# Five state places, paced norm rows, paired chunks and a third pre-computed pair of side gates in a two-layer hybrid step on eight cores

**Trace summary.** One profiled execution on the slowest core, in us unless ns is written; L12 is line 12 of the kernel. 1 busy time (PEld: TensorE's weight loads), 2 busy tenths in 40 slices (PEclk: granted clock), 3 DMA queues, 4 the chain that ended last, 5 costly groups with the idle time before them and its releaser, 6 DMA issues.

```text
span 4802.3 us, 89030 instructions; the slowest of 8 cores (4787.4 to 4802.3 us)
## 1 busy us (share of the span) xinstructions
PE 4541.7 (95%) x31248; PEld 2867.5 (60%) x31248; DVE 2619.6 (55%) x5356; ACT 1596.5 (33%) x3270; POOL 906.3 (19%) x1358
## 2 busy tenths in 40 slices
PE   1799899999999999999999989999999999999999
PEld 0354455666655776767655445556665567777776
DVE  1456656665546455454665566566654654646363
ACT  1234433332215222222243353333322432222222
POOL 1121200000100333333103111000010014141404
PEclk9899999999999999999999999999999999999999
DMA  9876833346684988889775655333478359494948
GB/s 197 140 127 117 199 65 61 63 75 149 113 207 82 150 134 139 137 136 143 166 186 101 111 135 119 64 56 70 99 148 202 94 92 148 76 152 73 153 74 125
DMA packets 266306, 585.56 MB, mean 122 GB/s; under 512 B 43792, under 2 KB 137488, under 8 KB 265616
## 3 DMA queue, kind: packets, MB, share of 16 engines
q0 software_dynamic: 176000, 459.35, 57.6%
q1 hardware_dynamic: 89872, 120.52, 8.0%
HBM read 818.05 MB, written 129.76 MB: 197 GB/s over the span
## 4 chain that ended last, share of the span: by engine, by line
PE 86%; DMA 5%; DVE 5%; issue 2%; ACT 1%; another core or an unknown queue 1%; POOL 0%; SPq 0%; DVEq 0%; ACTq 0%; POOLq 0%
PE psum L1294 37%; PE psum L1100 17%; PE psum L825 13%; PE psum L1095 5%; PE psum L881 4%; DVE arena L1719 3%; PE psum L964 1%; PE psum L1126 1%; DMA arena<-wm 1%; PE psum L1138 1%; DVE arena L1725 1%; DMA arena<-xin 1%; ACT arena L1305 1%; PE psum L811 1%; PE psum L1018 1%
## 5 line engine op out<-in xcount | busy, mean ns | idle before, releaser
L1294 PE MATMUL psum<-arena 128*128 128x320 f16 x13216 | 1806.4, 299 | 6.3 <-DVE arena L1719 2.2
L1294 PEld LDWEIGHTS psum<-arena 128*128 128x128 f16 x13216 | 1286.2, 98 | 526.8 <-issue 30.5
L1719 DVE TENSOR_TENSOR arena<-arena 128x1024 f16<-128x1024 f16 (+11 forms) x2105 | 1066.8, 526 | 270.0 <-ACT arena L1305 97.7
L1100 PE MATMUL psum<-arena 128*128 128x320 f16 x6720 | 1013.4, 300 | 10.3 <-DVE arena L1719 10.0
L1725 DVE SCALAR_TENSOR_TENSOR arena<-psum,arena 128x320 f32<-128x320 f32 (+3 forms) x924 | 452.1, 501 | 918.0 <-ACT arena L1305 521.5
L1100 PEld LDWEIGHTS psum<-arena 128*128 128x128 f16 x6720 | 638.8, 98 | 307.2 <-issue 66.6
L1305 ACT ACTIVATE arena<-psum,arena 128x512 bf16<-128x512 f32 (+4 forms) x928 | 489.6, 557 | 945.1 <-PE psum L1294 567.6
L1305 ACT ACTIVATE arena<-psum 128x320 f32<-128x320 f32 (+6 forms) x846 | 396.9, 472 | 1026.4 <-PE psum L1294 457.0
L1305 ACT ACTIVATE arena<-arena 128x320 f16<-128x320 f32 (+8 forms) x902 | 496.8, 569 | 642.5 <-DVE arena L1719 298.6
L825 PE MATMUL psum<-arena 128*128 128x512 f16 (+1 forms) x3648 | 679.0, 348 | 3.2 <-ACT arena L1305 2.4
L825 PEld LDWEIGHTS psum<-arena 128*128 128x128 f16 x3648 | 360.3, 100 | 315.0 <-issue 17.2
(11 more groups left out here) (98 smaller groups left out, 1936.2 us busy)
## 6 DMA issues: line engine op xcount, KB each, us to landing
arena<-w POOLq DMA_DIRECT2D x256, 512.0 KB, 8.3
arena<-wm POOLq DMA_DIRECT2D x192, 512.0 KB, 8.6
arena<-wg POOLq DMA_DIRECT2D x128, 512.0 KB, 5.6
y<-arena POOLq DMA_DIRECT2D x256, 160.0 KB, 8.9
xs<-arena POOLq DMA_DIRECT2D x192, 160.0 KB, 9.4
arena<-xin SPq DMA_DIRECT2D x32, 640.0 KB, 32.6
arena<-xs SPq DMA_DIRECT2D x32, 640.0 KB, 22.7
arena<-dftA POOLq DMA_DIRECT2D x32, 512.0 KB, 7.5
```

The source lines that it names most:

```text
L1100: ins = pe.matmul(o[:, 0:SUBS], lhsT=wt(kc), rhs=rhs(kc), start=first and kc == 0, stop=kc == 7, skip_group_check=True)
L1294: ins = pe.matmul(o[:, 0:SUBS], lhsT=wt(kc), rhs=rhs(kc), start=first and kc == 0, stop=kc == 7, skip_group_check=True)
L1719: dve.tensor_tensor(out=o, in0=a, in1=b, op=op).then_inc(vc.sem, vc.tick(*keys))
```

**Timings so far.**

| what | value |
|---|---|
| time, median of 3 | 4809.29 us (lowest 4806.73) |
| the profiled execution: its own time, its span | 4803.8 us, 4802.3 us |
| spans of the eight cores | 4787.4 to 4802.3 us |
| PE busy | 4541.7 us, 95% |
| DVE busy, ACT busy, POOL busy | 55%, 33%, 19% |
| chain that ended last: PE, DMA, DVE, issue | 86%, 5%, 5%, 2% |

**Reference program.**

```python
def _layer(x, cond, lw, h0, lat):
    ...
    mod = (jax.nn.silu(cond) @ w_mod + b_mod)[:, None, :]  # (b or 1, 1, 6D)
    sh1, sc1, g1, sh2, sc2, g2 = jnp.split(mod, 6, axis=-1)
    h = _rms(x) * (1 + sc1) + sh1
    proj = h @ w_in
    q, k, v, f_in, xbc, z, dt_raw, uv, gate_logits = jnp.split(
        proj, np.cumsum(IN_SPLITS)[:-1].tolist(), axis=-1)
    ...
    # A: grouped-query attention with QK-norm
    o_att = _attend(q_use.reshape(b, L, ATT_KV_HEADS, ATT_GROUP, HEAD_DIM), keys, vals)
    # B: Fourier mixing
    o_fnet = _fourier(f_in)
    # C: bidirectional Mamba-2 SSD (forward and backward chunked scans)
    o_ssm, s_fin = _mamba(xbc, z, dt_raw, conv_w, conv_b, a_log, dt_bias, d_skip, ssm_g, h0)
    # D: chunked gMLP spatial gating
    o_gmlp = _gmlp(uv, gmlp_g, w_s, b_s)
    br = jnp.stack([o_att, o_fnet, o_ssm.astype(o_att.dtype), o_gmlp], axis=2)  # (b,L,4,MIX_W)
    gates = jax.nn.sigmoid(gate_logits.reshape(b, L, N_BRANCH, D_MODEL))
    merged = jnp.sum(gates * jnp.einsum('blkw,kwd->blkd', br, w_branch), axis=2)
    x = x + g1 * (merged @ w_out)
    h2 = _rms(x) * (1 + sc2) + sh2
    x = x + g2 * (jnp.square(jax.nn.relu(h2 @ w_ff1)) @ w_ff2)
    return x, k, v, s_fin
```

**Modification.** It has four parts. The scan states rotate through five places, with one more for the loaded backward state, and the first backward step, which has no state to carry, makes no state product. The norm rows are spread by a budget of time per dense block, the norm's sums come two blocks after the group's last block and the spread three, and they use banks of their own (7 and 6), which leaves six for the dense blocks. The chunks of modulation run in pairs. Row-block pair 5 of branch 3 is also computed in the scan stage as "fill", and the weights that set the scan's steps among the other work are raised from 1.0 to 1.2 and from 1.8 to 2.3.

```diff
-FILLP = (6, 7)
+FILLP = (5, 6, 7)
...
+ROOM = {"x": 2.05, "t2": 2.05, "h1": 2.1, "u": 2.9}
+def by_group(kind, blocks):
+    return [(kind, b, g) for g in GORD for b in blocks]
+def normed(a, blocks_a, b, blocks_b):
+    parts = []
+    due = []
+    rows = []
+    room = 0.0
+    for kind, blocks in ((a, blocks_a), (b, blocks_b)):
+        part = []
+        for k, blk, g in by_group(kind, blocks):
+            if kind == b:
+                while any(st[1] == g for st in rows):
+                    part.append(rows.pop(0))
+            part.append((k, blk, g))
+            if rows:
+                room += ROOM[kind] * (1.0 if g < 2 else 0.45)
+            else:
+                room = 0.0
+            while rows and room > 0.0:
+                room -= 0.76 if rows[0][1] < 2 else 0.42
+                part.append(rows.pop(0))
+            for d in due:
+                d[0] -= 1
+            while due and due[0][0] == 0:
+                st = due.pop(0)[1]
+                part.append(st)
+                if st[0] == "spread":
+                    rows += [("ap", st[1], fc) for fc in range(16)]
+            if kind == a and blk == blocks[-1]:
+                part.append(("flush",))
+                due += [[2, ("norm", g)], [3, ("spread", g)]]
+        parts.append(part)
+    return parts
...
-                side.append((1.0 if side else 7.0, (k, c)))
+                side.append((1.2 if side else 7.0, (k, c)))
...
-            side.append((1.0, ("d", c - 1)))
+            side.append((1.2, ("d", c - 1)))
...
-            side.append((1.8, ("w", i)))
+            side.append((2.3, ("w", i)))
...
-            side.append((1.8, ("x", i - 2)))
+            side.append((2.3, ("x", i - 2)))
...
-            out.append(("mod",) + mods[nm])
-            nm += 1
+            out.extend(("mod",) + m for m in mods[nm:nm + 2])
+            nm += 2
...
-        Sb = [A(127 + 2 * i, [512], F32) for i in range(3)]
+        Sb = [A(kb, [512], F32) for kb in (127, 129, 131, 82, 84)]
+        Sback = A(80, [512], F32)
...
+                B06 = (0, 1, 2, 3, 4, 5)
+                NBANK = {GORD[0]: 7, GORD[1]: 6, GORD[2]: 7}
...
-                    o = take(key, B07)
+                    o = put(key, NBANK[g])
...
-                                if (pi, s_) in ((2, 1), (6, 0)):
-                                    mod(l, 5, 2 * p + pi // 6)
+                                if (pi, s_) == (5, 0):
+                                    mod(l, 5, 2 * p)
+                                    mod(l, 5, 2 * p + 1)
...
-                            if c >= 2:
-                                w.wait_ge(*at("sb", l, c - 2))
-                            if c >= 4 and c % 2 == 0:
-                                w.wait_ge(*at("ns", l, 0, c - 3))
+                            if c >= 4:
+                                w.wait_ge(*at("sb", l, c - 4))
+                            if c >= 6 and c % 2 == 0:
+                                w.wait_ge(*at("ns", l, 0, c - 5))
...
-                        if 9 <= n <= 12:
+                        if 2 * FILLP[0] - 3 <= n <= 12:
```

More of the change, by code:

```diff
@@ L142, in spread @@
     return [items[len(items) * i // n:len(items) * (i + 1) // n] for i in range(n)]
[L145 to L160, removed]
+ROOM = {"x": 2.05, "t2": 2.05, "h1": 2.1, "u": 2.9}
[31 more added lines that the diff above has]
+        parts.append(part)
+    assert not due and not rows
+    return parts
 def order_scan(l):
@@ L474, in mods_proj @@
             m = m[:len(m) - (26 if l == 0 else 16)]
+            places = [("x", b) for b in range(6 if l == 0 else 8)]
             if l == 0:
[L476 to L479, removed]
+                places = [("q", i) for i in (2, 5, 8)] + [("z", i) for i in (3, 7)] + places
+            return dict(zip(places, [m[i:i + 2] for i in range(0, len(m), 2)]))
         def parts_ff(l):
@@ L486, in parts_ff @@
                 early = [(1, s, kc) for s in (0, 1, 2) for kc in range(16)][max(0, 13 * q - 4):13 * q + 9] if l == 0 else []
+                early = [early[i:i + 2] for i in range(0, len(early), 2)]
                 if q == 0:
                     out.append((("head",), []))
-                out += list(zip(pairs, spread(early, len(pairs))))
+                out += [(p, [m for two in ms for m in two]) for p, ms in zip(pairs, spread(early, len(pairs)))]
                 down = [("down", q, i, i + (4 if l == 0 and q == 3 else 8)) for i in range(4 if l == 0 and q == 3 else 8)]
@@ L496, in steps_u @@
         def steps_u(l):
-            return groups("u", range(4), 1 if l else None, False)
+            return normed("t2", TAIL[3:], "u", range(4))[1] if l else by_group("u", range(4))
         def steps_out():
-            return [("x", b, g) for b in XORD[:NXS] for g in GORD] + groups("x", XORD[NXS:], None, True)
+            return [("x", b, g) for b in XORD[:NXS] for g in GORD] + normed("x", XORD[NXS:], "h1", HEAD)[0]
         def steps_head():
-            return groups("h1", HEAD, 1, False)
+            return normed("x", XORD[NXS:], "h1", HEAD)[1]
         def steps_tail():
-            return [("t2", b, g) for b in TAIL[:3] for g in GORD] + groups("t2", TAIL[3:], None, True)
+            return [("t2", b, g) for b in TAIL[:3] for g in GORD] + normed("t2", TAIL[3:], "u", range(4))[0]
         def weights(l):
@@ L553, in weights @@
                 out.append(("pow", "q", l, t))
-                if ("q", i) in mp:
-                    mod((l,) + mp["q", i])
+                for m in mp.get(("q", i), ()):
+                    mod((l,) + m)
                 if i == 3:
@@ L558, in weights @@
             for i in range(NT):
-                if ("z", i) in mp:
-                    mod((l,) + mp["z", i])
+                for m in mp.get(("z", i), ()):
+                    mod((l,) + m)
             for i, b in enumerate((4, 5, 6, 7, 0, 1, 2, 3)):
@@ L565, in weights @@
                         use("wx", l, b)
-                    if ("x", i, g) in mp:
-                        mod((l,) + mp["x", i, g])
+                        for m in mp.get(("x", i), ()):
+                            mod((l,) + m)
             for st in order_scan(l):
@@ L600, in weights @@
                 mods = [(l, 5, kc) for kc in (2 * p, 2 * p + 1)] if k == 0 else []
-                for name in names[:2] + tuple(("wm",) + m for m in mods) + names[2:]:
+                for name in names + tuple(("wm",) + m for m in mods):
                     need(*name)
                 if k == 0:
-                    for name in (names[0], ("wb",) + late, ("wm",) + mods[0], names[1], ("wm",) + mods[1]):
+                    for name in (names[0], ("wb",) + late, ("wm",) + mods[0], ("wm",) + mods[1], names[1]):
                         use(*name)
@@ L913, in tensor @@
                             turn_q(i - 2)
-                        if ("q", i) in mp:
-                            mod(l, *mp["q", i])
+                        for m in mp.get(("q", i), ()):
+                            mod(l, *m)
                     w.wait_ge(*at("wz", l))
@@ L920, in tensor @@
                             turn_q(8 + i)
-                        if ("z", i) in mp:
-                            mod(l, *mp["z", i])
+                        for m in mp.get(("z", i), ()):
+                            mod(l, *m)
                     def sums(c0, c1):
@@ L937, in tensor @@
                             dense(("x", l, b, g), g, ("wx", l, b), H, hk, B07, range(16), g == 1)
-                            if ("x", i, g) in mp:
-                                mod(l, *mp["x", i, g])
+                        for m in mp.get(("x", i), ()):
+                            mod(l, *m)
                         if i == 2:
@@ L1072, in tensor @@
                             c = NT - 1 - i
+                            if i == 0:
+                                continue
                             o = take(("bo", l, i), (0, 1, 2))
@@ L1509, in scalar @@
                             i = st[1]
-                            if i < 3:
+                            if 0 < i < 3:
                                 state_back(i)
@@ L1908, in vector @@
                             rotate(i - 1)
-                        if ("q", i) in mp:
-                            mod_end(l, *mp["q", i])
+                        for m in mp.get(("q", i), ()):
+                            mod_end(l, *m)
                     rotate(NT - 1)
@@ L1915, in vector @@
                         stt_(ztok[:, t, :], TMP[t % 4], 1.0, bank("z", l, t), ALU.add, ALU.mult, ("free", "z", l, t))
-                        if ("z", t) in mp:
-                            mod_end(l, *mp["z", t])
+                        for m in mp.get(("z", t), ()):
+                            mod_end(l, *m)
                     w.wait_ge(*at("dt", l))
@@ L1957, in vector @@
                         stt_(d, r[:, 256:1024:256], nw2[:, b:b + 1], d, ALU.mult, ALU.add, ("conv", l, b))
-                        for g in GORD:
-                            if ("x", i, g) in mp:
```

(32 more changed lines are left out.)

43 lines of the change are left out of this document (17 added, 26 removed).

**Predicted.** TensorE was taken to bound the kernel nearly everywhere, with PE busy 95% of the span. The terms came to minus 44 us, of which 38 was taken off for overlap and new waits: 4771 us, 8 in 10 between 4740 and 4800.

**Outcome.** Change in run time: +1.6%.

| | before | changed |
|---|---|---|
| times | 4806.7 to 4809.3 us | 4877.9, 4890.3 us |
| the profiled execution: its own time, its span | 4803.8, 4802.3 us | 4890.3, 4888.7 us |
| ratio changed to before | | 1.0158, 95% interval 1.0102 to 1.0215 |

The kernel became slower by some 76 us. Executions, and cores of a trace, of a die that ran at a clearly lower clock are left out of every time and ratio here, because they are longer for any kernel.

A forecast was written before the change was run, and what follows sets the result against it.

The forecast's parts named there:

- 22 us of closed gaps in the scan: Both scan stages: wider step spacing, more state places and third fill pair close about half of 45 us PE idle.
- 6 us of clock: Both scan stages: with fewer gaps the granted clock regains half its loss over 404 us, roughly 5% and 3%: minus 6.
- 9 us at the norm boundaries: Norm boundaries: sums and spreads one or two blocks later remove most of 7.2 us idle and 8.4 us waits.
- 10 us from paired chunks: Modulation chunks on PE: 160 chunks stand in 80 pairs, each saving about 0.12 us of ramp: minus 10.
- 3 us for the third pair: Third fill pair: 18.5 us as fill in the scan against 16.9 us as gates; plus 3 over two layers.
- bunched chunks that wait for their DMA: Modulation chunks: a new small wait, one reason for taking 38 off instead of 44 us; no size of its own.
- The strongest way to the other side: Scan: third pair crowds VectorE and queues, stage grows 18.5 us, no gap closes, attention waits more: about 4830 us.

**Why the prediction was wrong.**

The forecast was 4771 us, with 4740 to 4800 us as its range, from a sum of small gains: 22 us of closed gaps in the scan, 6 us of clock, 9 us at the norm boundaries and 10 us from paired chunks, against 3 us for the third pair. It came to 4877.9 and 4890.3 us, a ratio of 1.0158.

**The main cause is the order of the ring's loads in the eight last gate units of each layer (those of branch 0, after the attention), a term that the sum did not have.** The change loads the branch weight ahead of the two modulation chunks. That weight is used longest, and the six places are filled in order, so four loads of 512 KB wait for it and then start at once. This reorder put alone into the kernel before took 4886.9 to 4891.9 us, a ratio of 1.0171 (1.0147 to 1.0196), with the same lists of instructions on TensorE, VectorE and ScalarE. Taken back alone in the changed kernel, it brought the profiled span from 4888.7 to 4829.9 us. The forecast named "bunched chunks that wait for their DMA", and gave these, the loss of one bank and the overlap of its terms 6 us together. It looked at where the chunks' matmuls stand and not at the list that feeds the ring. In the last gate units TensorE's idle time rose from 6 to 31 us in the first layer. GpSimd's loads, in two lots some 10 us apart before, had pauses of 10 to 16 us and then came four in a row, and a unit took 25 to 29 us in place of 20.4.

The profiled spans add up in three steps. With the old load order and without the third pair, the rest of the change took 4797.6 us, 4.7 us less than the kernel before. The third pair added 32.3 us, and the load order 58.8 us.

The reorder costs more where the chunks run apart. The last gates grew by 45 and 42 us in the kernel before, and in the changed kernel they are 28 and 31 us longer than with the old order. With the chunks apart the first one is wanted as soon as its load has been issued, and TensorE waited 36.9 us for modulation weights in one layer. As a pair late in the unit they waited 13.4 us, and TensorE another 17.4 us behind VectorE. The clock widened the difference: it was 0.90 in the last gate units with the chunks apart and 0.97 with pairs, after 0.99, and the same matmuls took 179.1 and 171.0 us, after 166.0 us. So the pairing softened what the reorder cost.

**The third pair of fill was priced at +3 us and cost 32.3 us** (4829.9 us with three pairs and 4797.6 us with two, all else alike; 30.7 us in the mean of the eight cores). Three things were missed:
- Its gate products as fill took 41.2 us over the two layers, not the 37 us of the forecast.
- The gates gave back 23.5 us of products, where the forecast took off 33.8 us (224 products at 0.151 us). With three pairs the clock granted in the attention stages was 0.98 and 0.97, with two 0.99, and before 1.00. The branch products did come out even (10.5 us more, 10.9 us less), as forecast.
- The attention's value products waited 28.1 us for VectorE where they had waited 9.6 us. Why VectorE frees their banks later is not shown.

These make 36 us. A wait at the start of the gates that, of these two kernels, only the one with two pairs has takes 18 us off again. The other 14 us were not told apart.

**"About half of these 45 us" of idle time in the scans was not closed.** Between the same bounds PE idled 49.9 us in the two scans before and 51.6 us after. The two layers went apart: in the mean of the eight cores the idle time of the second scan fell from 24.3 to 17.5 us, as the forecast wanted, and that of the first rose from 24.9 to 29.5 us. The wait of the backward products for their copies did go, from 13.3 to 4.2 us. In the first scan other waits took its place, for modulation chunks (14.7 us, 5.1 us before) and for a gate weight (6.7 us, 1.8 us before). The granted clock did not come back either, 0.94 and 0.98 after 0.95 and 0.97. The 6 us for it did not follow from its own words, as half of 5% and 3% of the two stages is 8 us.

**The paired chunks** came near their size. They took 73.8 us after 81.0 us, 7.2 us less of 10 us forecast, and 71.0 us in the changed kernel with the old load order. The 0.12 us per pair was assumed. In the trace before 19 pairs of chunks stand together already, and 78 after, so some 59 pairs were new and not 80. In the scan of the first layer a pair also waits for two loads. With two pairs of fill and the old spacing, single chunks there waited 6.0 us and paired ones 12.5 us in the mean of the eight cores, and the scan took 200.0 us against 209.1 us.

**The norm boundaries** gained nearly nothing of the 9 us forecast. In the mean of the eight cores the two output projections with their norm took 202.0 and 202.3 us, after 203.8 and 203.9 us. Their idle time stayed (5.6 and 5.5 us, after 5.5 and 5.8), and what they won came with the clock, 1.00 and 0.99 after 0.98. The stretch from the last half-size products of the first MLP over its last dense blocks, the norm and the next layer's projections to the second scan grew from 328.0 to 331.0 us, with 10.8 us of idle time after 6.1 us. The waits of the norm's matmuls stayed (15.7 us against 14.6 us), and the dense blocks, which had one bank less, waited 7.3 us for ScalarE instead of 2.4 us. That the lost bank is the reason was not tried. All stages outside scans and gates together took 8.5 us less on the slowest cores and 4.9 us less in the mean of the eight, most of it in the half-size products of the first MLP (891.7 to 888.4 us), where paired chunks stand.

The strongest way to the other side was said to be VectorE and the queues crowded by the third pair, at about 4830 us. That is where the changed kernel ends once the load order is put back (4831.5 us), and it is in part luck. The attention did wait more, as that way had it. But in the first scan with three pairs TensorE waited only some 3 us for VectorE, and its time went to the products and to modulation weights. What is left of the change without the third pair, the reorder, the wide spacing and the pairs in the scan took 4792.5 us, beside 4805.5 us of the kernel before; that gain has no interval.

**What to carry to other kernels.**

With a ring that is filled in order, the list of loads is a schedule of its own. For each load, ask which earlier load's place it takes and when that one is last used; put the longest-lived operand last in its group, so that nothing urgent stands behind it. Work moved into a stage with idle time is free only as far as that idle time is really filled: measure PE's idle time of the stage before and after, and what the stage it leaves gives back in fact. A pair of steps waits for the later of its two loads, so pair them only where both loads have long landed.

**What the runs showed of the hardware.**

The time at which loads were issued, rather than throughput, bound the last gate units of the changed kernel: the stage's DMA was busier in the faster kernel (0.73 against 0.62). The gate loads of 512 KB took 7.1 us at the median from issue to landing before, and 11.7 us when two modulation loads were issued just ahead of them. The issue lines of the DMA view in those windows, before and then changed:

```profile
arena<-wg POOLq DMA_DIRECT2D x14, 512.0 KB, 7.1
```

```profile
arena<-wg POOLq DMA_DIRECT2D x14, 512.0 KB, 11.7
```

The Trainium skill, in "DMA: Bandwidth & Descriptors", section "Rules for kernel authors", advises to issue a DMA early and to wait for it late. The trace agrees: the same loads of the same bytes cost TensorE 25 us more idle time in one layer's last units when they were issued late and in one lot.

The granted clock was 1.00 over the attention stages before, and 0.98 and 0.97 in the kernel with three pairs and the old load order, where PE idled 24.1 and 24.9 us, in pieces of at most 3.6 us, instead of 16.4 and 16.8 us. In the last gate units of the first layer the same matmuls took 166.0 us at a clock of 0.99 with 6 us of idle time before. They took 171.0 us at 0.97 with 31 us in the changed kernel, and 179.1 us at 0.90 with 38 us, in waits of up to 6.2 us, where only the load order was changed. So the stalls cost more than their own length, by slower matmuls beside them: 5 and 13 us here.
